# One program per engine, low-rank products one by one, two roundings moved, a norm's row moved up

### What is the reference?

```python
h = x
f = _swiglu(_rmsnorm(h, ffn1_pre_g), ffn1_w_gate, ffn1_w_up, ffn1_w_down)
h = h + 0.5 * _rmsnorm(f, ffn1_post_g)

u = _rmsnorm(h, mix_pre_g)
proj = u @ w_in
(nq, nkc, nvc, nks, nvs, nkw, nvw, ngate,
 gq, gk, gv, gdown, gog) = jnp.split(proj, split_points, axis=-1)
o_nsa = _nsa(nq, nkc, nvc, nks, nvs, nkw, nvw, ngate, ...)     # then RMSNorm
g_pre = gdown @ gla_gate_up + gla_gate_bias                    # rank 16
g_log = jax.nn.log_sigmoid(g_pre) / 16
o_gla = _gla(gq, gk, gv, g_log)                                # then RMSNorm, times silu(gog)
h = h + _rmsnorm(jnp.concatenate([o_nsa, o_gla], -1) @ w_out, mix_post_g)

f = _swiglu(_rmsnorm(h, ffn2_pre_g), ffn2_w_gate, ffn2_w_up, ffn2_w_down)
h = h + 0.5 * _rmsnorm(f, ffn2_post_g)
h = h + _rmsnorm((p @ ple_proj) * jax.nn.sigmoid(h @ ple_gate), ple_post_g)
```

### What was edited?

The second block is gone: its five programs are now functions (`sp_late`, `pool_late`, `act_late`, `dve_late`, `pe_late`) called at the end of the five programs of the first block, with a few waits in place of the meeting of all engines. Their bodies are moved word for word but for these waits. `gate_inputs` is called inside the tiles gv 1 and gv 2. The first two units of gv are rounded behind the tiles tok 1 and tok 2. The sum of norm 3 is added up in two parts, and its products, those of norm 4, the rounding of kc and vc on ScalarE and three emptied tiles on VectorE come earlier. Of 14 filler products ahead of the joined tiles 3 stay.

```diff
 ROUND_AT = {}
 for _u in range(U_IN, UNIT_OF["gv3"]):
-    ROUND_AT.setdefault(last_tile(_u), []).append(_u + SLOTS)
+
+    _v = {UNIT_OF["gv0"]: V_AT["tok", 1], UNIT_OF["gv1"]: V_AT["tok", 2]}.get(_u + SLOTS, last_tile(_u))
+    ROUND_AT.setdefault(_v, []).append(_u + SLOTS)
...
-    PARTS = {k: [range(0, 3), range(3, 6), range(6, 8)] if k == 2 else [range(KC)] for k in NORM_ORDER}
+    PARTS = {k: [range(0, 3), range(3, 6), range(6, 8)] if k == 2 else [range(0, 4), range(4, 8)] if k == 3 else [range(KC)] for k in NORM_ORDER}
...
+    def sp_late(sp):
+        sp.wait_ge(v_ready, len(V_TILES))
...
+    def pool_late(pool):
+        pool.wait_ge(v_ready, len(V_TILES))
...
+    def act_late(act):
...
+    def dve_late(dve):
...
             dve.wait_ge(a_ready, 1)
+            dve.wait_ge(masks_made, 13)
...
+    def pe_late(pe_):
...
+        pe_.wait_ge(g_dve, G_SCANNED + 2)
+        pe_.wait_ge(gx_ready, 4)
+        pe_.wait_ge(cmp_kept, 4)
         for j in range(4):
...
+        pe_.wait_ge(masks_made, 13)
+        for v in range(len(V_TILES) - 3, len(V_TILES) - 1):
+            pe_.wait_ge(*bank_emptied(v))
         scores(0)
+        pe_.wait_ge(*bank_emptied(len(V_TILES) - 1))
         scores(1)
...
         @block.scalar
...
-            for n in ("kc", "vc"):
-                act_round(act, UNIT_OF[n], (f_ready, R_OUT))
+                if c in (4, 5):
+                    act_round(act, UNIT_OF[("kc", "vc")[c - 4]], (f_ready, R_OUT))
...
+            act_late(act)
 
         @block.vector
...
             dve_rest(dve, UNIT_OF["kc"])
-            for c in range(1, KC):
-                dve_add(dve, 3, c)
+            for part in PARTS[3]:
+                for c in part[1:]:
+                    dve_add(dve, 3, c)
             dve_rest(dve, UNIT_OF["vc"])
             dve_norm(dve, 3)
...
-                for v in {4: (0, 1), 5: (2,), 6: (3,)}.get(c, ()):
+                for v in {3: (0, 1), 4: (2,), 5: (3,)}.get(c, ()):
                     empty_tile(dve, "dve", v)
...
+            dve_late(dve)
 
         @block.tensor
...
-            NORMS_AT = {(4, 3): lambda: pe_sum_up(pe_, 3), (4, 6): lambda: pe_row(pe_, 3),
-                        (5, 2): lambda: pe_sum_up(pe_, 4), (5, 5): lambda: pe_row(pe_, 4),
+            NORMS_AT = {(4, 1): lambda: pe_sum_up(pe_, 3), (4, 4): lambda: pe_row(pe_, 3),
+                        (5, 0): lambda: pe_sum_up(pe_, 4), (5, 3): lambda: pe_row(pe_, 4),
                         (9, 0): lambda: pe_sum_up(pe_, 5), (9, 4): lambda: pe_row(pe_, 5)}
...
+            GATE_INPUTS_AT = {("gv", 1, 2): 0, ("gv", 1, 4): 1, ("gv", 1, 6): 2, ("gv", 2, 1): 3}
+
             def token_tile(dst, name, t, c0, c1, width, chunks=2):
 
                 for k in range(KC):
+                    if (name, t, k) in GATE_INPUTS_AT:
+                        gate_inputs(GATE_INPUTS_AT[name, t, k])
...
             def gate_inputs(j):
 
                 pair, h = divmod(j, 2)
+                if j == 0:
+                    pe_.wait_ge(gd_kept, 2)
+                    pe_.wait_ge(small_loaded, 64)
+                if j == 3:
+                    pe_.wait_ge(gx_ready, 1)
...
                     pe_.wait_ge(rb_kept, 3)
-                    for _ in range(14):
+                    for _ in range(3):
                         pe_.matmul(PS[:, norm_bank(4), 0:P], ident[:, :], ident[:, :], start=True, stop=True)
...
-                if (name, i) == ("gv", 1):
-                    pe_.wait_ge(gd_kept, 2)
-                    pe_.wait_ge(small_loaded, 64)
-                    for j in range(3):
-                        gate_inputs(j)
                 if name == "gv" and i < 4:
                     compress(NW1 + 2 * i)
                     compress(NW1 + 2 * i + 1)
...
-                if (name, i) == ("gv", 1):
-
-                    pe_.wait_ge(gx_ready, 1)
-                    gate_inputs(3)
...
+            pe_late(pe_)
```

More of the change, by code:

```diff
@@ L1158, in build, with item_width, scores_of @@
     G_SCANNED = 1 + PAIRS * SEQ // SCAN
+    ITEMS = [(SLC, hd) for hd in range(HEADS)] + [(WIN, hd) for hd in range(HEADS)] + [(CMP, 0)]
+    KEY_TILES = [(SLC, t) for t in range(NT)] + [(WIN, t) for t in range(WT0, NT)] + [(CMP, 0)]
+    PV_BANK = {SLC: 6, WIN: 7, CMP: 0}
+    BRANCH_DONE = {SLC: 4, WIN: 8, CMP: 9}
+    TURN_AFTER = {5: [0], 6: [1], 7: [2], 8: list(range(3, len(KEY_TILES)))}
+    def item_width(it):
+        return {SLC: SEQ, WIN: WINW, CMP: HEADS * CMPW}[ITEMS[it][0]]
+    def scores_of(it):
+        bank = 2 * (it % 2)
+        return PS[:, bank:bank + 2, :].rearrange("p a b -> p (a b)")
@@ new lines, in key_rows, with turn_bank, chunks_of, used @@
+    def key_rows(n):
+        return CMPW if KEY_TILES[n][0] == CMP else P
+    def turn_bank(i):
+        return 2 + i % 2
+    def chunks_of(i):
+        lo = 4 * (1 - i) if i < 2 else 4 * (i % 2)
+        return lo, lo + 4
+    GATE_PARTS = [(0, HALF, 6), (HALF, HALF // 2, 7), (HALF + HALF // 2, HALF // 2, 0)]
+    MIX_NORM, PRE_NORM, FFN2_NORM, PLE_NORM = range(4)
+    def used(u):
+        return unit_used, u - U_OUT
+    FFN2_EVENTS = {FFN2_AT["gu", t] + (3 if t > 0 else 0) + SLOTS: ("silu", t) for t in range(ITERS)}
@@ new lines, in build @@
+    FFN2_EVENTS.update({FFN2_AT["gu", t + 1] + (1 if t > 2 else 2) + SLOTS: ("split", t) for t in range(LAST)})
+    FFN2_EVENTS[FFN2_AT["down", LAST - 1] + SLOTS] = ("split", LAST)
+    def sp_late(sp):
+        sp.wait_ge(v_ready, len(V_TILES))
+        sp.dma_start(early_gains[:, :, :], A["early_gains"]).then_inc(gains_loaded, 16)
+        sp.wait_ge(kend_turned, 4)
+        sp.wait_ge(own_exp, 2)
+        sp.dma_start(p_raw[:, :, :], A["pt"]).then_inc(p_loaded, 16)
+        for u in range(U_OUT + 4, RAW_MORE + RAWS):
+            sp_load(sp, u)
+        sp.wait_ge(go_done, 1)
+        for u in range(RAW_MORE + RAWS + 4, RAW_MORE + RAWS + 8):
+            sp_load(sp, u)
+        sp.wait_ge(pv_done, len(KEY_TILES))
+        for u in range(RAW_MORE + RAWS + 8, RAW_MORE + RAWS + MORE):
+            sp_load(sp, u)
+        sp.dma_start(late_gains[:, :, :], A["late_gains"]).then_inc(late_loaded, 16)
+        for u in range(RAW_MORE + RAWS + MORE, U_END):
+            sp_load(sp, u)
+        for b in range(2):
+            sp.wait_ge(tok_h, 5 + b)
+            sp.dma_start(out[:, b * HALF:(b + 1) * HALF], h_tok[:, b * HALF:(b + 1) * HALF]).then_inc(y_stored, 16)
+        sp.wait_ge(y_stored, 32)
@@ new lines, in pe_late, with scores, turn, values @@
+    def pe_late(pe_):
+        def scores(it):
+            if it >= 2:
+                pe_.wait_ge(exp_done, it - 1)
+            b, hd = ITEMS[it]
+            to = scores_of(it)
+            if b == CMP:
+                for i in range(HEADS):
+                    cols = to[:, i * CMPW:(i + 1) * CMPW]
+                    pe_.matmul(cols, qT[:, i * P:(i + 1) * P], kcT[:, :], start=(i == 0), stop=True, skip_group_check=True)
+                    pe_.matmul(cols, identb[:, :], neg_cmp[:, :], start=False, stop=True, skip_group_check=True)
+                    mm = pe_.matmul(cols.rearrange("p (a b) -> p a b", a=NT), neg_tileb[:, :],
+                                    identb[0:NT, 0:NT].unsqueeze(2).to_broadcast([NT, NT, CMPW // NT]), start=False, stop=True,
+                                    skip_group_check=True)
+            else:
+                keys, t0, w = (ksT, 0, SEQ) if b == SLC else (kwT, WT0, WINW)
+                for c0 in range(0, w, HALF):
+                    c1 = min(w, c0 + HALF)
+                    n = (c1 - c0) // P
+                    first = t0 + c0 // P
+                    pe_.matmul(to[:, c0:c1], qT[:, hd * P:(hd + 1) * P], keys[:, c0:c1], start=True, stop=True)
+                    mm = pe_.matmul(to[:, c0:c1].rearrange("p (a b) -> p a b", a=n), neg_tileb[:, :],
+                                    identb[0:NT, first:first + n].unsqueeze(2).to_broadcast([NT, n, P]), start=False, stop=True,
+                                    skip_group_check=True)
+                    if b == WIN and c0 == 0:
+                        mm = pe_.matmul(to[:, 0:P], identb[:, :], neg_past[:, :], start=False, stop=True, skip_group_check=True)
+                    if c1 == w:
+                        mm = pe_.matmul(to[:, w - P:w], identb[:, :], neg_future[:, :], start=False, stop=True, skip_group_check=True)
+            mm.then_inc(s_ready, 1)
+        def turn(n):
+            b, t = KEY_TILES[n]
+            pe_.wait_ge(exp_done, BRANCH_DONE[b])
+            if n == 0:
+                pe_.wait_ge(a_masked, 1)
+            if n == 1:
+                pe_.wait_ge(st_kept, 3)
+            if n >= 2:
+                pe_.wait_ge(pt_kept[n % 2], n // 2)
+            at0 = P_OFF[b] + (t - (WT0 if b == WIN else 0)) * P
+            for hd in range(HEADS):
+                mm = pe_.transpose(PS[0:key_rows(n), 4 + n % 2, hd * P:(hd + 1) * P], prob[:, hd, at0:at0 + key_rows(n)], ident[:, :])
+            mm.then_inc(pt_ready, 1)
+        def values(n):
+            b, t = KEY_TILES[n]
```

(185 more changed lines are left out.)

825 lines of the change are left out of this document (295 added, 530 removed).

### What does the profiler show before the change?

One profiled execution on the slowest core, in us unless ns is written; L12 is line 12 of the kernel. 1 busy time (PEld: TensorE's weight loads), 2 busy tenths in 40 slices (PEclk: granted clock), 3 DMA queues, 4 the chain that ended last, 5 costly groups with the idle time before them and its releaser, 6 DMA issues. The chain is left out here.

```text
span 1064.6 us, 13108 instructions; the slowest of 8 cores (1059.1 to 1064.6 us)
## 1 busy us (share of the span) xinstructions
PE 1042.5 (98%) x4960; PEld 858.1 (81%) x4960; DVE 733.5 (69%) x1110; ACT 427.3 (40%) x684; POOL 3.6 (0%) x18
## 2 busy tenths in 40 slices
PE   8999999999999999999999999999999999989996
PEld 6878888888888888888888888888888766878885
DVE  6796856667586756667586757788623535689995
ACT  7663223232313223232313224543412544578885
POOL 0000000000000000000000000000000000000000
PEclk9999999999999999999999999999999999999998
DMA  8112111121111111121111115301453133599991
GB/s 258 41 41 78 60 40 60 40 79 40 42 58 60 60 40 60 40 80 40 43 57 60 60 40 157 120 1 67 158 168 99 50 95 131 194 297 332 326 339 52
DMA packets 32574, 108.13 MB, mean 102 GB/s; under 512 B 3688, under 2 KB 4480, under 8 KB 32256
## 3 DMA queue, kind: packets, MB, share of 16 engines
q1 hardware_dynamic: 32368, 107.25, 31.2%
q10 hardware_dynamic: 144, 0.05, 0.0%
HBM read 106.76 MB, written 0.52 MB: 101 GB/s over the span
## 5 line engine op out<-in xcount | busy, mean ns | idle before, releaser
L844 PE MATMUL PS<-x_op,r_hi 128*128 128x512 f32 x1120 | 344.8, 389 | 0.0
L844 PEld LDWEIGHTS PS<-x_op,r_hi 128*128 128x128 f32 x1120 | 210.3, 188 | 43.6
L844 PE MATMUL PS<-x_op,r_lo 128*128 128x512 f32 x560 | 217.8, 389 | 0.0
L866 PE MATMUL PS<-h_hi,r_hi 128*128 128x512 f32 x352 | 138.2, 393 | 0.8 <-ACT fT L954 0.5
L866 PE MATMUL PS<-h_lo,r_hi 128*128 128x512 f32 x352 | 137.6, 391 | 0.0
L866 PE MATMUL PS<-h_hi,r_lo 128*128 128x512 f32 x352 | 137.5, 391 | 0.0
L972 DVE TENSOR_TENSOR fT<-fT,PS 128x512 f32<-128x512 f32 x160 | 105.9, 683 | 36.9 <-PE PS L866 36.9
L844 PEld LDWEIGHTS PS<-x_op,r_lo 128*128 128x128 f32 x560 | 105.1, 188 | 21.8
L543 ACT ACTIVATE r_hi<-w_raw 128x512 fp32r<-128x512 f32 x108 | 66.7, 622 | 101.6 <-PE PS L866 87.5
L543 ACT ACTIVATE r_hi<-s_raw 128x512 fp32r<-128x512 f32 x80 | 49.2, 626 | 91.3 <-PE PS L866 33.5
L866 PEld LDWEIGHTS PS<-h_hi,r_hi 128*128 128x128 f32 x352 | 66.4, 189 | 15.8 <-ACT fT L954 0.9
(11 more groups left out here) (341 smaller groups left out, 1678.5 us busy)
## 6 DMA issues: line engine op xcount, KB each, us to landing
w_raw<-in_weights SPq DMA_DIRECT2D x112, 512.0 KB, 3.7
w_more<-in_weights SPq DMA_DIRECT2D x60, 512.0 KB, 10.9
xT<-in_xt SPq DMA_DIRECT2D x2, 2048.0 KB, 13.4
w<-in_cmp_w SPq DMA_DIRECT2D x16, 256.0 KB, 3.3
x_first<-in_xt SPq DMA_DIRECT2D x7, 512.0 KB, 10.3
early_gains<-in_early_gains SPq DMA_DIRECT2D x1, 1536.0 KB, 14.6
late_gains<-in_late_gains SPq DMA_DIRECT2D x1, 1024.0 KB, 10.6
w_raw<-in_weights SPq DMA_DIRECT2D x4, 128.0 KB, 6.0
```

The lines of the kernel that those rows point to most:

```text
L844: mm = pe_.matmul(PS[:, bank, :], a, b, start=(OPENS[i] and j == 0 and s == 0), stop=(j == PAIRED - 1 and s == 2), skip_group_check=True)
L866: mm = pe_.matmul(PS[:, ring[r % 4], :], a, b, start=(c == 0 and s == 0), stop=(c == 1 and s == 2))
```

### What were the times without the change?

| | |
|---|---|
| median of 3 runs | 1068.21 us (1065.53 to 1078.33) |
| profiled execution, its own time | 1066.34 us |
| its span, slowest core (core 1) | 1064.6 us |
| spans of the 8 cores | 1059.1 to 1064.6 us |
| mean granted clock of the cores | 0.991 to 0.997 |
| TensorE busy (PE) | 1042.5 us, 98% |
| VectorE busy (DVE) | 733.5 us, 69% |
| ScalarE busy (ACT) | 427.3 us, 40% |
| data moved | 108.13 MB |

### Did it help?

Run time went down by 1.0%.

The changed kernel takes 1059.28 us (median of 4 runs, 1058.62 to 1060.11). Against the kernel before on the same chip the ratio is 0.990, with a 95% interval of 0.986 to 0.994. On a second chip the same kernel took 1059.62 us beside 1068.81 us, ratio 0.9925 (0.990 to 0.9945). So it is faster by about 9 us (the medians differ by 8.9 and by 9.2 us), about 1%. Runs in which one die was disturbed (1209.64 us among those of the kernel before) are left out of every ratio.

What follows compares the result with a forecast made beforehand. TensorE was taken as the limit through the whole changed stage. Terms 1.9 + 1.4 + 3.4 + 2.5 = 9.2 us, less 1 us, took 1066.3 us to 1058 us; predicted 1058.5 us, range 1054 to 1064.

Steps and rivals of the forecast that it cites:

- The border: Between the two blocks, ahead of the transposes after the last projection tile: TensorE's wait goes, 1.9 us.
- The wait for h_tok: At emptying h: gv's first two units are no longer rounded ahead of it, which takes TensorE's 1.4 us wait.
- The clock at the low-rank products: Gate inputs, 818 to 832 us: between full products the clock should hold, so most of 3.4 us lost work comes back.
- The norm's part: Norm to joined tiles: 5.2 us of TensorE, but VectorE sets the pace from 709 to 732 us, so 2.5 us booked.
- The two rows named for it: VectorE at the norm: earlier rounding (1.24 us idle before it) and one of seven adds saved (0.8 of 5.46 us).
- The forecast slower side: Fillers gone, TensorE stops for VectorE before the joined tiles; clock falls there and at the gate inputs: 1070 us.
- less 1: Deduction of 1 us for eight added one-column products and waits that form anew.

### Why was the prediction right in its time, and wrong in two of its terms?

The prediction gave 1058.5 us (1054 to 1064), and 1059.3 was measured. It added four terms, and the two worst erred in opposite directions.

**The main cause of the measured gain** is that three kinds of stop of TensorE went. They were the stop at the border between two blocks of programs, the wait for h_tok, a tile that ScalarE empties, behind two roundings of weights, and the stops at the norm together with 11 of its 14 filler products. Undone one at a time in the changed kernel (1059.3 us), the moved roundings cost 4.0 us (1063.3), the border 2.5 us (1061.8) and the norm's part 1.7 us (1060.9): 8.2 of about 9 us. In the kernel before the roundings alone brought 3.1 of 8.0 us on one chip, so they are the largest single part by the time. These prices compare different chips and are good to a microsecond or two: as ratios to the kernel before, border back (0.992 to 0.996) and norm back (0.992 to 0.996) overlap with the changed kernel (0.986 to 0.994, and 0.990 to 0.9945). What shows these two parts is their stretch of the trace, 2.8 and 2.5 us longer in the mean of eight cores, with all else as it was.

**The border, booked at 1.9 us from TensorE's wait: right, a little small.** Put back alone it cost 2.5 us. TensorE stopped 2.0 to 2.9 us, and from the last compression product to the output projection it took 84.0 instead of 81.2 us. In the kernel before five of eight cores also lost 1.7 us of work each to the clock behind it; with the border alone put back, one did.

**The wait for h_tok, booked at 1.4 us: right place, too small, and the cause told only in part.** The prediction named the roundings, and not the transfer that they wait for. With them put back, ScalarE stood 6.31 us for a weight unit that hadn't landed, with the ready tile behind it; that unit was rounded 4.3 us later in one core than in another. TensorE's stop was 0 to 1.7 us, the clock fell behind it in two of eight cores, and while the mean core took 1.5 us more, the slowest took 2.9 to 3.7 us more. The row of one core gave the stop, not the price. The Trainium skill (TensorE: Matmul & The Clock Gate, section What's actually happening) says that a gate sets the clock between two levels by how busy TensorE has been lately; the trace of these stops agrees in part: of the five cores that waited 0.7 to 1.7 us for h_tok, two had the drop of the granted clock shortly behind the stop (after stops of 1.7 and 1.2 us), and three had none (1.3, 0.8 and 0.7 us).

**The clock at the low-rank products (the gate inputs, of 16 rows), booked at 3.4 us: this step failed.** It said that the clock would hold once they stood between full products "so most of that comes back". The first half is true: spaced, no core lost clock there, in the changed kernel on two chips and in the kernel before with only this part. The second is not. The prediction priced the part by one unlucky core and gave the spacing no cost. It costs about 1.2 us in every core: at full clock the same 24 full products and three gate inputs took 10.31 us spaced and 9.22 us in a row, and the projections take 69.5 us in the best core against 68.3 us in the best one with the products in a row. Put back in a row they gave 1059.5 us against 1059.3; alone in the kernel before the spacing gave a ratio of 0.9995 (0.996 to 1.003), which leaves room for 3 to 4 us either way, and the projections there took 71.8 us in the mean against 71.4. With the products in a row the mean core was even 1.5 us faster (1053.8 against 1055.3 us), while the slowest was the same (1057.6).

**The norm's part, booked at 2.5 us instead of TensorE's 5.2: right in the stage, a little large in the time.** The stage fell from 52.0 to 49.5 us in the mean (51.7 to 52.2 before, 49.4 to 49.5 after), and with the part put back the kernel took 1060.9 us, 1.7 more. The two rows named for it, 1.24 and 0.8 us, add up to only 2.0, so the last half microsecond had no source, and VectorE did stand idle once between 709 and 732 us, 0.37 us at 722 us. VectorE sets the pace, as argued: 11 fillers fewer let TensorE come 2.3 us earlier and brought 0.8 us, since waits for the input's low part appeared; and a lost 1.7 us of clock lengthened the stage by only 0.5. The forecast slower side, a clock that falls once the fillers are gone, didn't come: no core lost clock between 690 and 1030 us in two profiled executions.

**The sum.** The terms added to 9.2 us, less 1: the 3.4 us that never came were mostly made up by roundings worth 1.7 to 2.6 us more than booked, and by 0.6 us at the border. The sum also started from the 1066.3 us of the one profiled execution, not from the median of 1068.2. The time came out right partly because errors cancelled, which is luck.

**Open.** Part by part, the mean core gets back 2.1 + 2.6 + 1.5 - 1.5 = 4.7 of its 7.2 us (1062.5 to 1055.3; 6.3 us where both kernels ran on one chip). The kernel before loses more clock than its parts alone: near 820 us it fell in four of eight cores, with only the gate inputs put back in two; near 870 us in five, with only the border put back in one. That stops add up in the clock would fit, but no run combined two parts, so it isn't shown.

### What carries over to other kernels?

When the metric is the slowest of several cores, price a stop by all cores: what it costs the mean core, and how often it drags the clock along in the unlucky one; here one part cost 1.5 us in the mean core and was neutral in the slowest, and another was worth 1.5 us in the mean and about 3 to 4 us in the slowest. Never put work that waits for a transfer ahead of emptying a finished tile on an engine that works in order. Before spreading small products to save the clock, count what each one set apart costs (here about 0.3 to 0.4 us), since every core pays that and only some lose clock.

### What did the runs show of the hardware?

The granted clock fell to its lower level while TensorE was busy without a gap in the profile: 4.00 of 4.00 us, with 16-row gate inputs and 63-column compression products in a row, and a clock of 0.50. In the seven profiled executions with full products between the gate inputs it fell there in none of 56 cores; in the three with the products in a row (the kernel before, the kernel before with only the roundings moved, and the changed kernel with the gate inputs put back) in 7 of 24. The section of the Trainium skill named above speaks of how busy TensorE was; by these rows busy time as the profile shows it doesn't tell whether the clock will hold. A stop was followed by a fall in some cores and not in others of the same execution, and its length alone doesn't tell which: with the border put back the clock fell in a core that had stopped 2.0 us and held in one that had stopped 2.9 us.

Four float32 products of 16 rows and 512 columns cost 1.2 us more set apart between full products than in a row (three of them 1.1 us, 10.31 against 9.22 us, at a granted clock of 1.00).
